# The value products of the windowed heads as two 64-column tiles with the probabilities streamed

**Trace summary.** The page is one execution under the profiler, slowest core; times in us unless marked ns, Lnnn a source line. Parts: engine busy times, 40 slices in busy tenths (PEclk is TensorE's granted clock), DMA queues, the critical chain, the costliest instruction groups (busy, mean ns, idle before and its releaser), DMA issues.

```text
span 228.6 us, 3360 instructions; the slowest of 8 cores (225.0 to 228.6 us)
## 1 busy us (share of the span) xinstructions
PE 198.8 (87%) x1122; PEld 170.4 (75%) x1122; DVE 167.2 (73%) x373; ACT 135.0 (59%) x279; POOL 117.2 (51%) x136
## 2 busy tenths in 40 slices
PE   0499999999699999999999998599995967989990
PEld 0499999998489989588788886379994735768760
DVE  4489995952769999999999999964755545764443
ACT  2599994653866936465442374657675356954332
POOL 2244430579519889999998466403233000993000
PEclk9999999999799999999999999799998897999998
DMA  5999989608801754957437100000533000570002
GB/s 69 276 316 289 216 260 234 162 10 133 227 0 24 187 159 98 265 153 203 134 106 215 49 1 1 3 0 14 157 103 87 8 0 0 108 169 4 0 1 92
DMA packets 13681, 25.91 MB, mean 113 GB/s; under 512 B 2272, under 2 KB 3424, under 8 KB 13664
## 3 DMA queue, kind: packets, MB, share of 16 engines
q1 hardware_dynamic: 13664, 25.70, 42.2%
HBM read 25.17 MB, written 0.52 MB: 112 GB/s over the span
## 4 chain that ended last, share of the span: by engine, by line
DVE 42%; PE 35%; ACT 7%; issue 6%; DMA 5%; POOL 3%; SPq 1%; POOLq 0%; DVEq 0%; ACTq 0%
DVE hits L1337 17%; PE psum L845 5%; PE psum L840 5%; PE psum L847 5%; PE psum L846 5%; PE psum L1040 5%; DVE cand L1365 4%; DVE acc L1364 3%; DVE mag L1361 3%; DMA wraw<-wrest 3%; DMA fraw<-wfirst 3%; ACT sm L711 2%; DVE sm L1401 2%; PE psum L1006 2%; DVE rank L1382 1%
## 5 line engine op out<-in xcount | busy, mean ns | idle before, releaser
L432 POOL TENSOR_TENSOR wlo<-wraw,whi 128x512 fp32r<-128x512 f32 x56 | 71.9, 1313 | 45.1 <-ACT whi L555 43.3
L845 PE MATMUL psum<-whi,uhi 128*128 128x512 f32 (+1 forms) x128 | 51.1, 399 | 0.8 <-POOL wlo L432 0.8
L846 PE MATMUL psum<-wlo,uhi 128*128 128x512 f32 (+1 forms) x128 | 49.5, 387 | 0.0
L847 PE MATMUL psum<-whi,ulo 128*128 128x512 f32 (+1 forms) x128 | 49.4, 386 | 0.0
L555 ACT ACTIVATE whi<-wraw 128x512 fp32r<-128x512 f32 (+1 forms) x62 | 36.5, 625 | 13.0 <-DMA wraw<-wrest 13.0
L1337 DVE TENSOR_SCALAR_CACHE_REDUCE hits<-score,cand 128x1024 uint8<-128x1024 f32 x31 | 39.4, 1270 | 0.0
L845 PEld LDWEIGHTS psum<-whi,uhi 128*128 128x128 f32 x128 | 24.7, 193 | 6.2 <-POOL wlo L432 2.4
L847 PEld LDWEIGHTS psum<-whi,ulo 128*128 128x128 f32 x128 | 24.5, 192 | 4.1
L846 PEld LDWEIGHTS psum<-wlo,uhi 128*128 128x128 f32 x128 | 24.7, 193 | 3.5
L1179 DVE TENSOR_TENSOR plo<-psum,phi 128x512 fp32r<-128x512 f32 x16 | 10.9, 690 | 16.1 <-ACT phi L565 12.9
L474 POOL TENSOR_TENSOR flo<-fraw,fhi 128x516 fp32r<-128x516 f32 x8 | 10.5, 1314 | 19.6 <-ACT fhi L592 19.6
(11 more groups left out here) (232 smaller groups left out, 449.2 us busy)
## 6 DMA issues: line engine op xcount, KB each, us to landing
wraw<-wrest SPq DMA_DIRECT2D x56, 256.0 KB, 3.5
xraw<-xt SPq DMA_DIRECT2D x7, 512.0 KB, 7.5
fraw<-wfirst SPq DMA_DIRECT2D x8, 258.0 KB, 6.2
wraw<-wkeys SPq DMA_DIRECT2D x6, 224.0 KB, 7.9
xraw<-xt SPq DMA_DIRECT2D x2, 256.0 KB, 5.6
caus<-caus SPq DMA_DIRECT2D x1, 512.0 KB, 4.9
h<-xrows SPq DMA_DIRECT2D x1, 512.0 KB, 5.9
fgain<-fgain SPq DMA_DIRECT2D x1, 512.0 KB, 6.8
```

What stands on the lines that cost most here:

```text
L432: g.tensor_tensor(split_of(c, 1)[:, k, 0:CHUNK_W[c]], raw, hi, ALU.subtract).then_inc(s_wlo, 1)
L845: te.matmul(dst, xh, wh, start=first, stop=False, **kw)
L846: te.matmul(dst, xh, wl, start=False, stop=False, **kw)
L847: return te.matmul(dst, xl, wh, start=False, stop=last, **kw)
```

**Starting point.**

| what | before |
|---|---|
| time, median of 3 (us) | 231.87 (231.77 to 233.31) |
| span of the profiled core (us) | 228.6 |
| times of the single runs (us); the profiled execution is one more, its own time is its span | 231.77, 233.31, 231.87 |
| busy: PE, DVE, ACT, POOL (us) | 198.8, 167.2, 135.0, 117.2 |
| 151 to 158 us: PE, DVE, ACT busy (us) | 7.00, 4.78, 5.20 |
| 158 to 166 us: PE, DVE, ACT busy (us) | 8.00, 4.47, 5.28 |
| 166 to 173 us: PE, DVE, ACT busy (us) | 7.00, 3.40, 5.12 |
| value products (line 1040), 151.7 to 171.9 us | 96 matmul records, 0.0 us idle before them |

**Task.**

```python
# one decoder layer, x is (1, 1024, 1024) float32
qa, ka, va, za, qb, ckv, zb, iq, ik, iw = split_columns(rmsnorm(x) @ w_in)
# branch A: 8 heads of 64, dilated windows (128,1), (512,4), (2048,16), merged by their denominators
o_a = dilated_mixture(qa, ka, va)          # softmax(q k^T) @ v, per head
y_a = rmsnorm(o_a * silu(za))
# branch B: 8 heads over the 256 keys that an indexer picks, values are a shared latent of 128
o_lat = indexed_sparse_attention(qb, kb, ckv, iq, ik, iw)
y_b = rmsnorm((o_lat @ w_uv per head) * silu(zb))
out = rmsnorm(x + concat([y_a, y_b]) @ w_out)
```

**Change tried.** A value product now has the values (128 keys x 64) as the stationary operand and the turned probabilities (128 keys x 128 queries) as the streamed one. The outputs of two heads go to PSUM partitions 0 to 63 and 64 to 127 of the same columns, tile by tile in turn. The output is transposed, so ScalarE copies it to SBUF (`values_out`), TensorE turns it back in four turns (`values_turn`), and VectorE divides by the denominators and gates all eight heads at once (`normalise_a`). The copied probabilities have four buffers instead of two. TensorE's order changes; VectorE's masks and copies keep theirs.

```diff
-        pt = at("pt", [P, 2, NKA], F32, U + 32 * K)
+        pt = at("pt", [P, SM_A, NKA], F32, U + 32 * K)
...
-        va = at("va", [P, TA, WIDTH + HD], F32, G + 12 * K)
+        va = at("va", [P, TA, WIDTH], F32, G + 12 * K)
...
+        oT = at("oT", [P, HA // 2, P], F32, G + 6 * K)
...
         def values_a(head):
-            c = head % GH * P
-            return psum[:, B_VALUES[head // GH], c:c + P]
+            lanes = slice(head % 2 * HD, head % 2 * HD + HD)
+            return psum[lanes, B_VALUES[0], head // 2 * P:(head // 2 + 1) * P]
...
             def p_copy(head):
-                if head >= 2:
-                    act.wait_ge(s_pv, head - 1)
-                bank_copy(("P", head, 0), pt[:, head % 2, 0:512], tbank(("P", head, 0)))
+                if head >= SM_A:
+                    act.wait_ge(s_pv, head - SM_A + 1)
+                bank_copy(("P", head, 0), pt[:, head % SM_A, 0:512], tbank(("P", head, 0)))
+
+            def values_out():
+                act.wait_ge(s_pv, HA)
+                a.activation(oT[:, :, :].rearrange("p n q -> p (n q)"), psum[:, B_VALUES[0], :], ACT.Copy)\
+                    .then_inc(s_ot, 1)
...
             exps(10)
+            values_out()
             w_high(out0 + 5)
             exps(11)
...
-            def values(head):
-                by_act, _ = freed(USE_AT[("P", head, 0)])
-                _, by_dve = freed(USE_AT[("P", head, 1)])
+            def pair_values(p):
+
+                by_act, _ = freed(USE_AT[("P", 2 * p + 1, 0)])
+                _, by_dve = freed(USE_AT[("P", 2 * p + 1, 1)])
                 pe.wait_ge(s_fa, by_act)
                 pe.wait_ge(s_fv, by_dve)
...
                 for j in range(TA):
-                    ins = te.matmul(values_a(head), pt[:, head % 2, j * P:(j + 1) * P],
-                                    va[:, j, head * HD:head * HD + P], start=(j == 0), stop=(j == TA - 1))
-                ins.then_inc(s_pv, 1)
+                    for head in (2 * p, 2 * p + 1):
+                        ins = te.matmul(values_a(head), va[:, j, head * HD:(head + 1) * HD],
+                                        pt[:, head % SM_A, j * P:(j + 1) * P], start=(j == 0), stop=(j == TA - 1))
+                        if j == TA - 1:
+                            ins.then_inc(s_pv, 1)
+
+            def values_turn():
+
+                pe.wait_ge(s_ot, 1)
+                for n in range(HA // 2):
+                    ins = te.matmul(psum[:, B_VALUES[1], n * P:(n + 1) * P], oT[:, n, :], ident[:, :], start=True,
+                                    stop=True, is_transpose=True)
+                ins.then_inc(s_ob_t, 1)
...
             p_turn(1)
-            values(0)
+            pair_values(0)
+            p_turn(2)
             pair_scores(2)
-            p_turn(2)
-            values(1)
             p_turn(3)
-            values(2)
+            pair_values(1)
+            p_turn(4)
             pair_scores(3)
-            p_turn(4)
-            values(3)
             p_turn(5)
-            values(4)
+            pair_values(2)
             scores(8)
             p_turn(6)
-            values(5)
             scores(9)
             p_turn(7)
-            values(6)
+            pair_values(3)
             scores(10)
-            values(7)
             scores(11)
+            values_turn()
...
             def pb_values(gr, j):
                 if j == 0:
-                    pe.wait_ge(s_on, gr + 1)
+                    if gr == 0:
+                        pe.wait_ge(s_ot, 1)
+                    else:
+                        pe.wait_ge(s_on, 1)
...
-            def normalise_a(gr):
...
+            def normalise_a():
+                dve.wait_ge(s_ob_t, 1)
+                step(v.reciprocal(rden[:, 0:HA], denom[:, 0:HA]))
+                src = psum[:, B_VALUES[1], :].rearrange("p (h d) -> p h d", d=HD)
+                step(v.tensor_tensor(oa[:, :].rearrange("p (h d) -> p h d", d=HD), src,
+                                     rden[:, 0:HA].unsqueeze(2).to_broadcast([P, HA, HD]), ALU.mult))
+                v.tensor_tensor(oa[:, :], oa[:, :], za[:, :], ALU.mult).then_inc(s_on, 1)
...
             mask(7)
-            normalise_a(0)
             p_copy(5)
...
             mask(11)
-            normalise_a(1)
+            normalise_a()
```

More of the change, by code:

```diff
@@ L311, in hybrid_layer @@
         s_tr, s_hi, s_fa, s_fv = sem("transposed"), sem("rounded_part"), sem("freed_by_act"), sem("freed_by_dve")
-        s_chi, s_clo, s_padv = sem("ckv_rounded"), sem("ckv_split"), sem("v_padded")
+        s_chi, s_clo = sem("ckv_rounded"), sem("ckv_split")
         s_keylow = sem("keys_split")
         s_sc, s_mk, s_ex, s_pv = sem("scores"), sem("masked"), sem("exps"), sem("values")
+        s_ot, s_ob_t = sem("a_values_out"), sem("a_values_turned")
         s_on, s_ol, s_uvd, s_ob = sem("a_gated"), sem("latent_out"), sem("uv_done"), sem("b_gated")
@@ L488, in _ @@
             pool.wait_ge(s_klo, KT)
-            g.memset(va[:, :, WIDTH:WIDTH + HD], 0.0).then_inc(s_padv, 1)
             pool.wait_ge(s_mi, 1)
@@ L788, in _ @@
                     w_high(out1 + j - OUT1_J)
-            act.wait_ge(s_on, 2)
+            act.wait_ge(s_on, 1)
             y_squares(0, oa[:, :])
@@ L1028, in p_turn @@
                 turn(("P", head, 1), tiles[4:TA])
-            def values(head):
-                by_act, _ = freed(USE_AT[("P", head, 0)])
-                _, by_dve = freed(USE_AT[("P", head, 1)])
+            def pair_values(p):
+                by_act, _ = freed(USE_AT[("P", 2 * p + 1, 0)])
+                _, by_dve = freed(USE_AT[("P", 2 * p + 1, 1)])
                 pe.wait_ge(s_fa, by_act)
                 pe.wait_ge(s_fv, by_dve)
-                if head == 0:
+                if p == 0:
                     pe.wait_ge(s_pev, len(UNITS) - 1)
-                    pe.wait_ge(s_padv, 1)
                 for j in range(TA):
-                    ins = te.matmul(values_a(head), pt[:, head % 2, j * P:(j + 1) * P],
-                                    va[:, j, head * HD:head * HD + P], start=(j == 0), stop=(j == TA - 1))
-                ins.then_inc(s_pv, 1)
+                    for head in (2 * p, 2 * p + 1):
[9 more added lines that the diff above has]
+                ins.then_inc(s_ob_t, 1)
             def query_turns():
@@ L1407, in p_copy @@
                 dve.wait_ge(s_tr, USE_AT[name] + 1)
-                if head >= 2:
-                    dve.wait_ge(s_pv, head - 1)
-                v.tensor_copy(pt[:, head % 2, 512:NKA], tbank(name)[:, 0:NKA - 512]).then_inc(s_fv, 1)
-            def normalise_a(gr):
[L1413 to L1420, removed]
+                if head >= SM_A:
+                    dve.wait_ge(s_pv, head - SM_A + 1)
+                v.tensor_copy(pt[:, head % SM_A, 512:NKA], tbank(name)[:, 0:NKA - 512]).then_inc(s_fv, 1)
+            def normalise_a():
[5 more added lines that the diff above has]
+                v.tensor_tensor(oa[:, :], oa[:, :], za[:, :], ALU.mult).then_inc(s_on, 1)
             for n in range(3):
```

**Forecast.** TensorE was taken to set the pace without a gap between 151 and 173 us. Waits net of savings 3.8, less 1.0 regained, plus 1.4 for the last exponential: 4.2 us more, so 236.0 us, range 233.6 to 240.5.

**Effect.** Change in run time: +2.6%.

The kernel after the change takes 238.55 us (median of 4 runs, 237.51 to 241.18) against 232.59 us for the kernel before in the same comparison: ratio 1.0265, 95% interval 1.0214 to 1.0315, slower. Measured once more, on another occasion, it took 238.09 us against 229.92 us: ratio 1.0312, interval 1.0228 to 1.0395. Ratios are taken over undisturbed runs only, medians over all, so where several executions of a kernel were disturbed its median lies above what its ratio says.

What follows compares the result with a forecast made beforehand.

Steps and rivals of the forecast that it cites:

- The waits: Branch A, TensorE ahead of and around the four pair products: idle for copies of turned heads, about 8.4 us in all.
- A pair product: Value products of two heads in branch A: overlapping 64-column tiles were to cost 1.34 us instead of 2.68.
- 4.0 us saved: Value products up to the tenth score product: saving expected from overlapping tiles, of about 5.4 us for eight heads.
- 3.8 us were entered: Up to the tenth score product: waits, with rounding, were to cost 3.8 us more than the tiles save.
- 1.0 us was to come back: Behind the tenth score product: 1.0 us regained, as the eleventh score product no longer stands behind a value product.
- The last exponential: ScalarE, end of branch A: starts about 1.4 us later behind the new copy and a rounding; the second branch waits for it.
- the turns back and the gating hide: End of branch A: four turns back, 0.4 us, and the longer gating hide behind the last exponential.
- Faster, 228 us, if the copies come early: ScalarE's own work, busy 15.6 of 22 us, sets the pace; about 4 us go; faster by over 1%: 0.06.
- 241 us if the tiles don't overlap: Column tiles don't overlap: four pair products cost 1.34 us more each, time 241 us; no separate chance given.

**Why the prediction was right.**

Forecast were 236.0 us, range 233.6 to 240.5, and slower with a chance of 0.84. Measured were 238.55 us.

The stage is the time on one core from the first turn of branch A to the first turn of branch B; full clock is a granted clock of 0.97 or more in it.

**The main cause.** The tiles shorten the products, but the order that they need leaves TensorE waiting for the copies of the turned heads, for longer than they save. A pair product needs both heads' copies, and VectorE makes the second head's only behind masks, ScalarE its own behind exponentials and weight roundings. With these copies alone moved ahead, the last value product ended 4.5 us earlier (20.8 instead of 25.3 us into the stage) and the kernel came back from 1.027 to 1.004 of the time before. With the order alone and the old products the kernel was 1.017 of it. At full clock the stage grew from 26.7 to 31.1 us. Of these 4.4 us, 2.06 us lie ahead of the end of the last product (23.20 to 25.26 us) and 2.34 us behind it (3.52 to 5.86 us). The order alone accounts for 1.66 us of the latter (5.18 us), since both last score products now follow that product. Of the other 0.68 us, 0.48 us are the copy of the transposed output in front of the last exponential, and 0.20 us pass between the last product and the mask of the first score product behind it (1.16 instead of 0.96 us).

**The overlap of the tiles was the whole saving, and here it saves nothing.** A pair product took 1.53 us instead of 2.68. But the last product ended 25.26 us into the stage with overlapping tiles, 25.24 us with the tiles one behind the other, and 25.27 us with the old 128-column products in the new order. In the last two the first head's product runs while the second head's copies are awaited; the pair product can't start until both are there. The page "TensorEngine Tiling (Array Packing)" of the Trainium skill states up to 2x under Theoretical Speedup for a dimension of 64. The trace has 1.75x for the pair (2.68 / 1.53), and no gain for the stage, 31.1 us with the overlap and without.

**Point by point.**
- The waits were forecast as 8.4 us by laying the durations of masks, copies and exponentials one after the other. By the starts in the changed kernel's trace (core 5, full clock) they are 1.7, 1.0 and 1.5, 1.0 and 1.1, and 1.5 us, together 7.9 us (a turn counted as 0.66 us). The mechanism and nearly the size were right. With the copies moved ahead 3.4 us of it stay.
- A pair product was forecast at 1.34 us and measured at 1.53 us: going into 64-column tiles and out again costs time, 0.25 us for a single head's product and the turn beside it, and with one head at a time this alone made the stage 2.0 us longer. This term was left out; in the changed kernel it is some 1.1 us (four products 0.19 us longer, two turns behind them 0.15 us longer).
- The forecast's own terms don't add up: waits of 8.4 us less 4.0 us saved are 4.4 us, and 3.8 us were entered. Its terms as written give 4.8 us for the stage and not 4.2. Measured at full clock, the last but one score product starts 4.5 us later (25.2 instead of 20.7 us into the stage).
- Behind that point 1.0 us was to come back, as the last score product no longer stands behind a value product. It is there: the masks of the last two heads start 1.15 us apart instead of 2.26. The last exponential was to start 1.4 us later behind the new copy and a weight rounding, and started 1.0 us later (1.04 us behind its mask instead of 0.04); the copy took 0.58 us from start to end, priced as 0.60.
- So the stage was forecast 4.2 us longer and measured 4.4 us longer at full clock (4.5 - 1.1 + 1.0). That the two are so close is partly luck: the slip of 0.6 us in the sum and the missing cost of the tiles lowered it, the waits and the last exponential were priced too high.
- That the turns back and the gating hide was right: gating ends at 177.97 us, ahead of the first rounding remainder of branch B at 178.83 us.
- **The term that was missed is the granted clock.** The forecast was made at full clock, with 4.2 us; measured are 6.0 us. Half the cores in the two traces of the changed kernel fell to 0.50 (1.2 GHz) in the middle of the stage, after a wait, and there the stage took 32.7 to 35.7 us instead of 31.1. The time is that of the slowest core. With the same waits filled by the first head's product no core fell in the middle of the stage, and the kernel took 234.6 us (234.3 to 235.2) where the changed one took 238.1 us (236.1 or more) beside it. Behind the stage 0.8 us more are lost (52.9 us to the end instead of 52.1, medians over cores). There the clock is 0.50 around the first turn of branch B on all 16 cores of the changed kernel; in the kernel before it is on 5 of 16, and these took 52.6 to 52.9 us from that turn on, the others 51.9 to 52.3 us. This points to the clock as well, but no run tested it by itself.
- Two rivals were named. "Faster, 228 us, if the copies come early" did not happen. Where the copies were made to come early the kernel was no faster than before either (233.2 against 230.7 us in the medians), as the end of the stage gave the gain back and three of eight cores ran the stage at a clock of 0.83. "241 us if the tiles don't overlap" fell outright: with tiles that don't overlap the kernel was faster than the changed one.

What stays open is why only half of the cores fall to the low clock at the same waits, why with the copies moved ahead three cores stayed at 0.50 for 13.7 us around the start of the stage, and whether copies moved ahead together with a score product kept behind the last turn would beat the kernel before.

**What to carry to other kernels.**

A faster product on the engine that sets the pace is worth only what its operands' arrival allows: before merging two products into one, look at when the second one's operand lands, since a merged product waits for the later of both and gives up the shadow in which the first one ran. When the order of one engine is changed, change the others' with it; here the copies, masks and exponentials kept an order that had been right for a different TensorE. And price waits on TensorE twice, once as the wait and once as the chance that the next microseconds run at half clock on the slowest core, as they did here on 8 of 16 cores. Then add the terms up once more: here a slip in the sum was hidden by other errors.

**What the runs showed of the hardware.**

- Two float32 products of 128x64 tiles in the two halves of the array overlap: 24 records (a product shows as two) in 1.53 us, where 24 of 128 columns take 2.68 us and 12 of 64 columns alone take 1.45 us. A tile of half the columns by itself is no faster than a full one.
- Going from full-array turns to 64-column tiles and back costs 0.25 us where turn and product alternate (0.80 instead of 0.66 us for the turn, 1.45 instead of 1.34 us for the product), and eight times made the stage 2.0 us longer.
- Stretches of 2 us in which TensorE was busy 0.44 us were followed by a granted clock of 0.50 on some cores, while others with the same waits stayed at 1.00. Such a fall in the middle of the stage was seen on 8 of 16 cores with the waits, and on none of 8 in the same order with the waits filled by products.
